# Four per-token statistics of the RMS norm: one padded tile against four small tiles

## What was changed

The one tile `stat` of 4 x 32 floats per partition (512 bytes), of which four columns of every 32 are used, is replaced by four tiles of four floats (16 bytes). No instruction is added, removed or reordered, and the four views keep their names and shapes. With the rounding to 32 bytes the four tiles take 128 bytes, so every tile that a scope allocates behind them stands 384 bytes lower.

```diff
--- before.py
+++ after.py
@@ -129,8 +129,7 @@
 
     def allocate(self, s, high=None, low=None):
 
-        stat = s.sb("stat", [P, 4, 32])
-        self.var, self.rvar, self.rstd, self.warm = [stat[:, i, 0:TT] for i in range(4)]
+        self.var, self.rvar, self.rstd, self.warm = [s.sb(what, [P, TT]) for what in ("var", "rvar", "rstd", "warm")]
         self.squared, self.var_ready, self.rstd_ready = s.sem("squared"), s.sem("var_ready"), s.sem("rstd_ready")
         self.xn_ready = [s.sem("xn_ready_by_scalar"), s.sem("xn_ready_by_vector")]
         self.turned = s.sem("turned")
```

## The computation

```
def rmsnorm(x, g):
    xf = x.astype(jnp.float32)
    y = xf * lax.rsqrt(jnp.mean(xf * xf, axis=-1, keepdims=True) + NORM_EPS)
    return (y * g.astype(jnp.float32)).astype(x.dtype)

def first_block(...):
    for l in range(DEPTH):
        h = rmsnorm(x, ffn1_norm[l])
        x = x + 0.5 * swiglu(h, ffn1_w_gate[l], ffn1_w_up[l], ffn1_w_down[l])
        h = rmsnorm(x, mix_norm[l])
        ...
        h = rmsnorm(x, ffn2_norm[l])
        x = x + 0.5 * swiglu(h, ffn2_w_gate[l], ffn2_w_up[l], ffn2_w_down[l])
    return rmsnorm(x, final_norm)
```

## Baseline

| | |
|---|---|
| median of 3 executions | 3421.25 us (3421.24 to 3426.88) |
| profiled execution | 3421.25 us, span 3419.3 us |
| TensorE matmul busy | 3224.4 us, 94% |
| TensorE weight load busy | 2597.3 us, 76% |
| VectorE busy | 2051.6 us, 60% |
| ScalarE busy | 1436.3 us, 42% |
| GpSimd busy | 256.5 us, 8% |
| granted TensorE clock, mean share | 0.968 |

### One profiled run, no edit

How to read it: one execution, slowest core, us unless ns; L and a number is a source line. 1 busy time by engine, 2 the same in 40 slices (tenths; PEclk the granted TensorE clock), 3 DMA queues, 4 the chain that set the end, 5 groups by cost and what they waited for, 6 DMA issues and landing times. The chain is left out here.

```text
span 3419.3 us, 40162 instructions
## 1 busy us (share of the span) xinstructions
PE 3224.4 (94%) x15436; PEld 2597.3 (76%) x15436; DVE 2051.6 (60%) x2658; ACT 1436.3 (42%) x1942; POOL 256.5 (8%) x219
## 2 busy tenths in 40 slices
PE   7999998999999999998999989888999789999995
PEld 6888776788878888767888878546688678877884
DVE  5555426555445544355555454554899868868997
ACT  4222225322222222344222232463688547636884
POOL 0000000000000000000000000341122200001331
PEclk9999999999999999999999989899999899999998
DMA  5332221334223331351333241300999621129995
GB/s 203 130 147 110 91 92 34 129 154 159 92 92 148 143 131 57 129 130 74 147 130 129 80 153 40 81 1 25 370 417 415 277 98 59 62 76 382 415 418 232
DMA packets 100134, 534.86 MB, mean 156 GB/s; under 512 B 21952, under 2 KB 22848, under 8 KB 51600
## 3 DMA queue, kind: packets, MB, share of 16 engines
q1 hardware_dynamic: 88752, 491.94, 37.8%
q0 software_dynamic: 6624, 24.12, 1.9%
q10 hardware_dynamic: 4608, 16.78, 1.2%
HBM read 509.64 MB, written 32.07 MB: 158 GB/s over the span
## 5 line engine op out<-in xcount | busy, mean ns | idle before, releaser
L454 ACT ACTIVATE ffn_silu_gate<-ffn_gate_up 128x512 f32<-128x512 f32 x88 | 52.6, 598 | 944.7 <-PE ffn_gate_up L117 944.7
L516 DVE TENSOR_TENSOR ffn_product<-ffn_silu_gate,ffn_gate_up 128x512 f32<-128x512 f32 x88 | 60.5, 688 | 549.1 <-ACT ffn_silu_gate L454 549.1
L2793 DVE TENSOR_TENSOR moe_low<-moe_raw,moe_high 128x2048 fp32r<-128x2048 f32 x144 | 344.6, 2411 | 30.8 <-ACT moe_high L2687 30.7
L115 PE MATMUL ffn_down<-ffn_down_high,ffn_hid_high 128*128 128x512 f32 x704 | 278.9, 396 | 0.5 <-DVE x_tok L540 0.5
L540 DVE SCALAR_TENSOR_TENSOR x_tok<-ffn_down,x_tok 128x512 f32<-128x512 f32 x352 | 232.3, 688 | 77.4 <-PE ffn_down L117 73.8
L2687 ACT ACTIVATE moe_high<-moe_raw 128x2048 fp32r<-128x2048 f32 x144 | 274.2, 1917 | 9.8 <-PE moe_bank L117 9.8
L116 PE MATMUL ffn_down<-ffn_down_low,ffn_hid_high 128*128 128x512 f32 x704 | 277.9, 395 | 0.0
L117 PE MATMUL ffn_down<-ffn_down_high,ffn_hid_low 128*128 128x512 f32 x704 | 277.7, 394 | 0.0
L115 PE MATMUL ffn_gate_up<-ffn_h_high,w 128*128 128x512 f32 x704 | 276.7, 393 | 0.0
L116 PE MATMUL ffn_gate_up<-ffn_h_low,w 128*128 128x512 f32 x704 | 274.6, 390 | 0.0
L117 PE MATMUL ffn_gate_up<-ffn_h_high,w 128*128 128x512 f32 x704 | 274.6, 390 | 0.0
(11 more groups left out here) (613 smaller groups left out, 7356.3 us busy)
## 6 DMA issues: line engine op xcount, KB each, us to landing
moe_raw<-in_moe_w SPq DMA_DIRECT2D x192, 1024.0 KB, 8.3
ffn_raw_gate_up<-in_ffn_gate_up SPq DMA_DIRECT2D x85, 1024.0 KB, 5.8
ffn_ada_w<-in_ada_w SPq DMA_DIRECT2D x32, 1536.0 KB, 7.1
ffn_raw_down<-in_ffn_down SPq DMA_DIRECT2D x88, 512.0 KB, 3.5
mixer_w_raw<-in_mix_w SPq DMA_DIRECT2D x22, 1024.0 KB, 5.1
hgrn_w_raw<-in_hgrn_w SPq DMA_DIRECT2D x19, 1024.0 KB, 5.0
moe_y<-moe_y ACTq DMA_DIRECT2D x32, 512.0 KB, 7.6
nsa_w_raw<-in_nsa_w SPq DMA_DIRECT2D x13, 1024.0 KB, 6.2
```

Source lines behind the costliest of these rows:

```text
L115: pe.matmul(out, lhsT[0], rhs[0], start=first, stop=False)
L454: act.activation(silu_gate[slot][:, :], gate_up_ps[2 * slot][:, :], ACT.Silu).then_inc(silu_done, 1)
L516: dve.tensor_tensor(product[slot][:, :], silu_gate[slot][:, :], gate_up_ps[2 * slot + 1][:, :], ALU.mult)\
L2793: dve.tensor_tensor(low[n % SPLITS][:, :, :], raw[n % RAWS][:, :, :], high[n % SPLITS][:, :, :].bitcast(FP32), ALU.subtract)\
```

## On the chip

Change in run time: +0.91%.

The kernel takes 3455.42 us (3454.1 to 3457.12, four runs) against 3423.57 us before. The ratio is 1.0091, 95% interval 1.0078 to 1.0103: slower by 31.9 us between the medians, outside the forecast range of 3414 to 3430 us.

What follows compares the result with a forecast made beforehand. The prediction took TensorE to bound the stages where the change acts. With no removed or added term left, the sum was 3421.25 + 0 us; it predicted 3421.5 us, with a range of 3414 to 3430 us.

Steps and rivals of the forecast that it cites:

- the statistics themselves give back nothing: Head of eight stages: each root's 205 ns and 1.2 us wait for VectorE stay as they are, giving back 0 us.
- TensorE bounds the stages: Stages where the change acts: matmuls busy 373.16 of 376 us in the first feed-forward, 297.90 of 310 us in hgrn.
- the rows show no price for a difference of offsets: Tiles behind the statistics, now differing by 128 bytes from those ahead: profile rows of VectorE and TensorE show no cost.
- the term of 0 us for the moved tiles: All tiles behind the statistics: their move by 384 bytes adds 0 us to the kernel time.
- The rival: Feed-forwards: operand pairs at unequal offsets cost TensorE 2 ns on each of 4,224 wide matmuls, 8.4 us, 3430 us; chance 0.15.

## Afterwards

### Why the prediction was wrong

The main cause: the change moves every tile behind the statistics down by 384 bytes, so they start at another offset within 256 bytes, by 128, than the tiles ahead of them (`w0`, `hid`). TensorE loads the next weights while it streams the current operand, and where the two start at different offsets within 256 bytes, its wide fp32r matmuls follow each other every 232.4 ns instead of every 226.7 ns. The kernel went from 3423.57 to 3455.42 us. With 384 unused bytes put back behind the four small tiles it took 3425.28 us (ratio to before 1.0006, interval 0.9993 to 1.002).

**That the statistics themselves give back nothing** was right. The root took 205 ns and its waits in the feed-forwards 4.7 against 4.8 us, and the kernel with four small tiles and unmoved neighbours is as fast as before.

**That TensorE bounds the stages** was right, and it is why the loss shows undiminished: the matmuls of the first feed-forward are busy for 379.79 instead of 373.16 us, and the four feed-forwards and two mixers end 33.7 us later, measured at the start of nsa.

**That the rows show no price for a difference of offsets** is the step that failed, and with it the term of 0 us for the moved tiles, which measured 31.9 us. The prediction saw that the offset between the tiles ahead and behind changes by 128 bytes, and then took three comparisons as proof that this is free. Two were of VectorE (688 ns for the add on `x_tok` and for the product behind the statistics, 2292 and 2286 ns for the weight splits), and in none of these instructions did two operands in SBUF start at different offsets. After the change the split into `w0` does have them, with its source 128 bytes off, and it still takes 2292 ns: VectorE shows no price. The third was TensorE's 389 ns in the feed-forward against 390 ns in moe, but in both of these the weights and the streamed operand start 64 bytes into 512. Every pair compared stood at equal offsets, so these rows could show neither a price nor its absence. Equal times of equal cases were read as evidence on an unequal case.

**The rival** named the right cause, an operand pair at unequal offsets on TensorE, and the right 4,224 matmuls of the feed-forwards. Its price of 2 ns each, for 8.4 us and 3430 us, was a guess without a row behind it. Measured are 5.6 to 5.8 ns, or 24.1 us for these matmuls. The mixers add to it: their 576 wide matmuls of `w` with `h`, slowed alike, would be another 3 us by estimate (576 x 5.7 ns). Some 3 us of the 31.9 us between the medians are not assigned to a group; the matmuls of the two mixers are busy 7.5 us longer in all. With a chance of 0.15 and a price under half of the real one it was set too low, and the upper end of the range with it.

**What tells the pair from other causes.** A difference of 256 bytes, made with 128 unused bytes behind the four small tiles, costs nothing (3424.59 us, ratio 1.0009), so it is the offset within 256 bytes that counts. With every tile of the program 128 bytes higher, so that all stand where only the moved ones did, the kernel took 3422.1 us (ratio 1.0009, 0.9995 to 1.0023): the absolute place is free. With only `h` off in the feed-forwards and mixers, it took 3457.61 us; `h` with `gate_up_high`, unslowed by the change, went from a median of 389 to 393 ns, and `down` with `hid` went back from 393 to 389 ns. Loads from memory show no difference that would explain it: the DMA share in the first feed-forward is 0.32 before and after. Nor does the clock: the granted clock there is 0.99 in both.

The Trainium skill's page "TensorE: Matmul & The Clock Gate", section "Step-by-step: what each phase is for", says that TensorE reads SBUF through two independent ports, one for the streamed operand and one for the weights; its page "SBUF — State Buffer", section "SBUF: two separate sides", says that TensorE never waits on anyone. The trace agrees that load and stream run at once: the next load starts within 0.01 us of the matmul ahead of it. It differs on how independent the two are: with the load 128 bytes off from the stream the next matmul follows 5.7 ns later, and here the measurement decides. What inside the memory or the engine slows the two is not shown by any run.

### What to carry to other kernels

Where TensorE bounds a stage and loads new weights for every matmul, keep the operands that it loads and streams at one offset within 256 bytes of a partition: 32, 64 and 128 bytes off cost 0.86%, 0.4% and 0.91% of this kernel, and 256 bytes cost nothing that could be measured. This was measured for fp32r matmuls of 512 columns with loads of 128, and for no other type or width. A small tile among large ones is enough to shift them, so round it up to a multiple of 256 bytes (as the padded tile of 512 was) or allocate it behind the large ones, which no run here tried, and after an edit of any tile's size compare the mean duration of each matmul group by its pair of tiles. A trace in which all pairs stand alike says nothing about pairs that do not.

### What the runs showed of the hardware that was not expected

- The price of unequal offsets between streamed operand and loaded weights (512 fp32r columns, 128 weight columns): 226.7 ns at 0 or 256 bytes, 229.0 ns at 64, 232.4 ns at 128, 233.3 ns at 32.
- It is not even from matmul to matmul: at 128 bytes the distances are mostly 230 to 233 ns, with 12 to 13% at 241 ns. At 64 bytes the distance behind the first, second and third product of a triple of `w` with `h` is 229.1, 231.3 and 226.3 ns, and why it alternates is open.
- At 32 bytes the price falls on the matmul that streams while weights from the other offset are loaded: 235 ns at the borders out of gate_up / h, 227 ns at those from w into gate_up.
- VectorE's 128x2048 subtraction took 2292 ns with its output in `w0` and 2285 ns with all operands behind the statistics, 2292 and 2286 ns before: no such effect.
